# First transfers by k tile, products of constants ahead of the first projection, and the sum of squares one unit later

## What was changed

- The first x transfer (two k tiles) and the first weight unit are each cut in two, in the order x of k = 0, weights of k = 0, x of k = 1, weights of k = 1; the splits of ScalarE and VectorE for that unit are cut alike, and the products of k = 0 wait for the first halves alone. Then come the other x pairs with units 1 to 3.
- The small parameters go through ScalarE's queue. The other inputs (rgw, first, x_tok, gains) go behind unit 11 in place of unit 3.
- TensorE first multiplies ones by the identity WARM = 8 times, into a bank that is written anew later.
- mean_squares, the root and the reciprocal move from slot 2 to slot 3; the root's function table is loaded there, and the read of the first full group (F) follows the reciprocal.
- The combine of the first own slot moves from the middle of the slot behind it to that slot's end; a full group waits for the read of each bank of the group before it, not for all four.

```diff
@@ -58,7 +58,7 @@
 K_ORDER = (0, 4, 1, 5, 2, 6, 3, 7)
 W_RG, W_SQ, W_SK, W_SV, W_HQ, W_F, W_I, W_G = range(8)
 TOKENS_ON_PARTITIONS = (W_I, W_SV)
-S_MEAN = 2
+S_MEAN = 3
 
 
 SLOTS = []
@@ -106,6 +106,7 @@
 BANK = {S_HQ: 0, S_GATE[0]: 1, S_GATE[1]: 1, S_SQ: 0, S_G: 0, S_GATE[2]: 1, S_GATE[3]: 1, S_GATE[4]: 0, S_GATE[5]: 0}
 
 NEAR = 10
+WARM = 8
 RING = 4
 RAW_OWN = 11
 RAW = RAW_OWN + 1
@@ -284,6 +285,7 @@
         par_in, rgw_in, xo_got, gains_got, first_got = (
             sem(n) for n in ("par_in", "rgw_in", "xo_got", "gains_got", "first_got"))
         out_sent = sem("out_sent")
+        x_first, first_half, hi_first, lo_first = sem("x_first"), sem("first_half"), sem("hi_first"), sem("lo_first")
         const_ready = sem("const_ready")
         hi_act, lo_dve, lo_pool, unit_used = (sem(n) for n in ("hi_act", "lo_dve", "lo_pool", "unit_used"))
         act_step, dve_step, pool_step = sem("act_step"), sem("dve_step"), sem("pool_step")
@@ -358,15 +360,20 @@
                     sp.wait_ge(merged_ready, 2)
                 sp.dma_start(raw_tile(U), wu[U]).then_inc(raw_there(U)[0], 16)
 
-            sp.dma_start(par[:], par_in_).then_inc(par_in, 16)
-            for q in range(4):
+            for k in range(2):
+                sp.dma_start(xin[:, k], xt[:, k]).then_inc(x_in[0] if k else x_first, 16)
+                sp.dma_start(raw_tile(0)[:, 512 * k:512 * k + 512], wu[0][:, 512 * k:512 * k + 512]).then_inc(
+                    raw_there(0)[0] if k else first_half, 16)
+            for q in range(1, 4):
                 sp.dma_start(xin[:, 2 * q:2 * q + 2], xt[:, 2 * q:2 * q + 2]).then_inc(x_in[q], 16)
                 load_unit(q)
+            for U in range(4, RAW):
+                load_unit(U)
             sp.dma_start(rgw, rgw_in_).then_inc(rgw_in, 16)
             sp.dma_start(first[:], first_in.partition_broadcast(P)).then_inc(first_got, 16)
             sp.dma_start(x_tok[:], xo_in).then_inc(xo_got, 16)
             sp.dma_start(gains[:], gains_in).then_inc(gains_got, 16)
-            for U in range(4, NU):
+            for U in range(RAW, NU):
                 load_unit(U)
             for half in range(2):
                 sp.wait_ge(y_done, half + 1)
@@ -501,9 +508,19 @@
                 mark(a_.activation(whi[:, F % RING], raw_tile(FULL_UNITS[F]), ACT.Copy), hi_act)
 
 
-            tables(SQRT_SET)
+            act.dma_start(par[:], par_in_).then_inc(par_in, 16)
+            tables(EXP_LN_SET)
             act.wait_ge(par_in, 16)
-            for q in range(KT // 2):
+
+            for k in range(2):
+                act.wait_ge(x_in[0] if k else x_first, 16)
+                mark(a_.activation(hhi[:, k], xin[:, k], ACT.Identity, scale=gain0[:, k:k + 1]), h_hi)
+                act.wait_ge(*(raw_there(0) if k else (first_half, 16)))
+                c = slice(512 * k, 512 * k + 512)
+                mark(a_.activation(whi[:, 0, c], raw_tile(0)[:, c], ACT.Copy), hi_act if k else hi_first)
+            for k in range(2):
+                mark(a_.activation(xsq[:, k], xin[:, k], ACT.Square), sq_done)
+            for q in range(1, KT // 2):
                 act.wait_ge(x_in[q], 16)
                 for k in (2 * q, 2 * q + 1):
                     mark(a_.activation(hhi[:, k], xin[:, k], ACT.Identity, scale=gain0[:, k:k + 1]), h_hi)
@@ -512,10 +529,12 @@
                 for k in (2 * q, 2 * q + 1):
                     mark(a_.activation(xsq[:, k], xin[:, k], ACT.Square), sq_done)
 
-            act.wait_ge(const_ready, 1)
-            act.wait_ge(ms_done, 1)
-            mark(a_.activation(rstd_row, pside[:], ACT.Sqrt, scale=1.0 / D, bias=epsb[:]), rs_ready)
-            mark(a_.activation(rstd_tok[:], pown[:, 1, 0:5], ACT.Sqrt, scale=1.0 / D, bias=epsb[:]), rs_ready)
+            def root_mean_squares():
+                tables(SQRT_SET)
+                act.wait_ge(const_ready, 1)
+                act.wait_ge(ms_done, 1)
+                mark(a_.activation(rstd_row, pside[:], ACT.Sqrt, scale=1.0 / D, bias=epsb[:]), rs_ready)
+                mark(a_.activation(rstd_tok[:], pown[:, 1, 0:5], ACT.Sqrt, scale=1.0 / D, bias=epsb[:]), rs_ready)
 
             def read_full(s):
 
@@ -608,8 +627,9 @@
                     softplus(0)
                 for F in split_units(s):
                     split_hi(F)
+                if s == S_MEAN:
+                    root_mean_squares()
                 if s == 2:
-                    tables(EXP_LN_SET)
                     step(a_.activation(ca, c_lam, ACT.Abs))
                     after()
                     step(a_.activation(ca, ca, ACT.Exp, scale=-1.0))
@@ -785,7 +805,6 @@
 
 
             dve.wait_ge(par_in, 16)
-            todo = list(range(RING))
 
             def add_square(k):
                 dve.wait_ge(sq_done, k + 1)
@@ -797,8 +816,13 @@
                 dve.wait_ge(h_hi, k + 1)
                 mark(v.scalar_tensor_tensor(hlo[:, k], xin[:, k], gain0[:, k:k + 1], hhi[:, k].bitcast(F32),
                                             ALU.mult, ALU.subtract), h_lo)
-                if k % 2 == 0:
-                    split_lo(todo.pop(0))
+                if k < 2:
+                    c = slice(512 * k, 512 * k + 512)
+                    dve.wait_ge(*((hi_act, 1) if k else (hi_first, 1)))
+                    mark(v.tensor_tensor(wlo[:, 0, c], raw_tile(0)[:, c], whi[:, 0, c].bitcast(F32), ALU.subtract),
+                         lo_dve if k else lo_first)
+                elif k % 2 == 0:
+                    split_lo(k // 2)
                 elif k >= 3:
                     if k > 3:
                         add_square(k - 3)
@@ -810,9 +834,6 @@
                                xsq[:, 0:1, PREV:S].to_broadcast((P, 2, OWN))), sq_added)
             mark(v.tensor_tensor(hown[:], xin[:, :, PREV:S], gain0.unsqueeze(2).to_broadcast((P, KT, OWN)),
                                  ALU.mult), own_ready)
-            dve.wait_ge(rs_ready, 2)
-            mark(v.reciprocal(rstd_tok[:], rstd_tok[:]), rstd_ready)
-            mark(v.reciprocal(rstd_row, rstd_row), rstd_ready)
             step(v.memset(rg_xp[:, :, 0:3], 0.0))
 
             def read_full(s):
@@ -882,9 +903,6 @@
 
             MIDDLE = [r for r in range(1, 7) if S_LEVEL[r] in S_LEVEL[r + 1:]]
             for s in range(S_TAIL):
-
-                if s == S_F + 3:
-                    read_full(s)
                 if s and SLOTS[s - 1][:2] == ("full", W_SK) and SLOTS[s - 1][4] == 3:
                     read_full(s - 1)
                 for r in range(7):
@@ -911,6 +929,11 @@
                     softplus_rest(0)
                 for F in split_units(s):
                     split_lo(F)
+                if s == S_MEAN:
+                    dve.wait_ge(rs_ready, 2)
+                    mark(v.reciprocal(rstd_tok[:], rstd_tok[:]), rstd_ready)
+                    mark(v.reciprocal(rstd_row, rstd_row), rstd_ready)
+                    read_full(S_F + 3)
 
 
                 if s == 4:
@@ -1068,17 +1091,20 @@
 
             def full_unit(what, U, u, mid):
                 group = FULL_SLOT.index(FIRST_SLOT["full", what])
-                wait_unit(U)
-                if u == 0 and group:
-
-                    pe.wait_ge(full_read, 4 * group)
+                if U:
+                    wait_unit(U)
                 for kk in range(2):
                     k = 2 * u + kk
+                    if U == 0:
+                        pe.wait_ge(*(lo_count(0) if kk else (lo_first, 1)))
                     if group == 0:
                         pe.wait_ge(h_lo, k + 1)
                     w = [x[:, FULL_INDEX[U] % RING, 512 * kk:512 * kk + 512] for x in (whi, wlo)]
                     h = [x[:, k] for x in (hhi, hlo)]
                     for j in range(4):
+                        if k == 0 and group:
+
+                            pe.wait_ge(full_read, 4 * (group - 1) + j + 1)
                         left, right = (h, w) if what in TOKENS_ON_PARTITIONS else (w, h)
                         left = [x[:, j * P:(j + 1) * P] for x in left]
                         mm(pacc[:, j], left[0], right[0], start=(k == 0), stop=False)
@@ -1243,11 +1269,14 @@
                     last = mm(pown[:, 1, j:j + 1], squares, ones[:, 0:1], start=True, stop=True)
                 last.then_inc(ms_done, 1)
 
+            pe.wait_ge(const_ready, 1)
+            for _ in range(WARM):
+                mm(pside[:, 0:P], ones[:], ident[:], start=True, stop=True)
             for s in range(S_TAIL):
                 kind, what, U0, n_units, u = SLOTS[s]
 
                 def mid():
-                    if s - 1 in OWN_INDEX:
+                    if s - 1 in OWN_INDEX and s - 1 != S_HQ:
                         combine_own(OWN_INDEX[s - 1])
                     if s == S_MEAN:
                         mean_squares()
@@ -1286,6 +1315,8 @@
                         if u == 1:
                             mid()
 
+                if s - 1 == S_HQ:
+                    combine_own(OWN_INDEX[S_HQ])
                 if s in S_GATES:
```

## The program it belongs to

```python
h = rms_norm(x, ln_gains[l, 0])
proj = h @ w_in[l]                       # 1024 x 7168
(rg_x, sb_q, sb_k, sb_v, hg_q, hg_f, hg_i, hg_g,
 gate_a, gate_b, gate_c) = jnp.split(proj, split_points, axis=-1)
y_a = rg_lru(causal_depthwise_conv(rg_x, ...), ...)
y_b = stick_breaking_attention(sb_q, sb_k, sb_v)
y_c = hgrn2_branch(hg_q, hg_f, hg_i, hg_g, ...)
merged = (sigmoid(gate_a) * (y_a @ w_branch[l, 0]) + sigmoid(gate_b) * (y_b @ w_branch[l, 1])
          + sigmoid(gate_c) * (y_c @ w_branch[l, 2]))
x = x + rms_norm(merged @ w_out[l], ln_gains[l, 1])
h2 = rms_norm(x, ln_gains[l, 2])
m = jnp.square(jax.nn.relu(h2 @ w_up[l])) @ w_down[l]
x = x + rms_norm(m, ln_gains[l, 3])
```

## The kernel as it stood

| | us |
|---|---|
| median of 3 runs | 322.36 (322.04 to 323.76) |
| the profiled execution, own time | 321.05 |
| its span on the slowest core | 318.6 |
| spans of the 8 cores | 314.7 to 318.6 |
| PE busy | 274.3 (86%) |
| ACT, DVE, POOL busy | 115.9, 109.1, 53.3 |
| moved by DMA | 77.61 MB, 244 GB/s over the span |

### One profiled run, no edit

The page is one execution under the profiler, slowest core; times in us unless marked ns, Lnnn a source line. Parts: engine busy times, 40 slices in busy tenths (PEclk is TensorE's granted clock), DMA queues, the critical chain, the costliest instruction groups (busy, mean ns, idle before and its releaser), DMA issues.

```text
span 318.5 us, 3802 instructions; the slowest of 8 cores (314.7 to 318.6 us)
## 1 busy us (share of the span) xinstructions
PE 274.3 (86%) x1244; PEld 158.5 (50%) x1244; DVE 109.1 (34%) x149; ACT 115.9 (36%) x171; POOL 53.3 (17%) x65
## 2 busy tenths in 40 slices
PE   0399999999998989999793999998769999996763
PEld 0386758858774336786572776336223333331110
DVE  0596798458666812100405800331231000000002
ACT  2781679940117226440599005942011111100001
POOL 2147521115114106132030000220000000000000
PEclk9999999999999999999998799999796999998998
DMA  6999989029406999940000979999999999999981
GB/s 147 322 352 333 334 237 302 25 90 266 173 0 164 308 338 339 337 169 0 0 2 0 337 256 250 333 324 346 335 356 286 319 344 353 331 335 302 340 323 42
DMA packets 21763, 77.61 MB, mean 244 GB/s; under 512 B 2672, under 2 KB 2928, under 8 KB 21744
## 3 DMA queue, kind: packets, MB, share of 16 engines
q1 hardware_dynamic: 21744, 77.37, 75.1%
HBM read 77.10 MB, written 0.26 MB: 243 GB/s over the span
## 4 chain that ended last, share of the span: by engine, by line
PE 59%; DMA 12%; ACT 10%; SPq 8%; issue 5%; DVE 5%; DVEq 0%; ACTq 0%
PE pown L1107 19%; PE pacc L1084 9%; PE pacc L1086 9%; PE pacc L1085 9%; SPq L359 7%; DMA raw<-in_wu 6%; DMA arena<-in_wu 6%; PE pown L1142 2%; ACT whi L501 2%; PE pown L1097 1%; PE pside L1232 1%; PE pacc L1208 1%; PE pacc L1219 1%; PE pside L1179 1%; PE pside L1160 1%
## 5 line engine op out<-in xcount | busy, mean ns | idle before, releaser
L1084 PE MATMUL pacc<-hhi,whi 128*128 128x512 f32 x96 | 39.5, 412 | 14.3 <-DVE wlo L783 14.3
L1086 PE MATMUL pacc<-hhi,wlo 128*128 128x512 f32 x96 | 38.0, 395 | 0.0
L1085 PE MATMUL pacc<-hlo,whi 128*128 128x512 f32 x96 | 37.9, 395 | 0.0
L1084 PE MATMUL pacc<-whi,hhi 128*128 128x512 f32 x64 | 26.7, 418 | 2.1 <-DVE arena L830 2.1
L1084 PEld LDWEIGHTS pacc<-hhi,whi 128*128 128x128 f32 x96 | 18.4, 192 | 19.8 <-issue 16.3
L390 POOL TENSOR_TENSOR wlo<-raw,whi 128x1024 fp32r<-128x1024 f32 x8 | 19.5, 2435 | 47.2 <-ACT whi L501 47.2
L783 DVE TENSOR_TENSOR wlo<-raw,whi 128x1024 fp32r<-128x1024 f32 x10 | 14.8, 1478 | 33.3 <-ACT whi L501 33.3
L1086 PE MATMUL pacc<-whi,hlo 128*128 128x512 f32 x64 | 25.9, 405 | 0.0
L1085 PE MATMUL pacc<-wlo,hhi 128*128 128x512 f32 x64 | 25.9, 405 | 0.0
L1051 DVE TENSOR_TENSOR arena<-pacc,gains 128x512 f32<-128x512 f32 x1 | 0.7, 692 | 67.4 <-ACT arena L759 67.4
L501 ACT ACTIVATE whi<-raw 128x1024 fp32r<-128x1024 f32 x18 | 18.9, 1053 | 11.5 <-DMA raw<-in_wu 9.2
(11 more groups left out here) (213 smaller groups left out, 393.0 us busy)
## 6 DMA issues: line engine op xcount, KB each, us to landing
raw<-in_wu SPq DMA_DIRECT2D x76, 512.0 KB, 14.1
arena<-in_wu SPq DMA_DIRECT2D x35, 512.0 KB, 18.2
late<-in_wu SPq DMA_DIRECT2D x28, 512.0 KB, 17.6
arena<-in_xt SPq DMA_DIRECT2D x4, 512.0 KB, 10.2
gains<-in_gains SPq DMA_DIRECT2D x1, 768.0 KB, 14.7
arena<-in_rgw SPq DMA_DIRECT2D x1, 512.0 KB, 12.6
gates<-in_wu SPq DMA_DIRECT2D x1, 512.0 KB, 19.0
x_tok<-in_xo SPq DMA_DIRECT2D x1, 256.0 KB, 12.0
```

The source lines that it names most:

```text
L1084: mm(pacc[:, j], left[0], right[0], start=(k == 0), stop=False)
L1085: mm(pacc[:, j], left[0], right[1], start=False, stop=False)
L1086: last = mm(pacc[:, j], left[1], right[0], start=False, stop=(k == KT - 1))
```

## On the chip

Faster: a run takes 1.1% less time than it did.

| | before | changed |
|---|---|---|
| median of 4 runs, us | 322.51 (322.04 to 323.76) | 318.83 (317.45 to 321.08) |
| ratio | 1 | 0.9886, 95% interval 0.9858 to 0.9915 |
| span of the slowest core in the profiled execution, us | 318.6 | 316.8 |

The kernel before ran again beside both rounds of experiments, with 317.45 and 317.25 us, so spans of different rounds can be compared to some 0.2 us.

The account below looks back on a forecast made before the run. TensorE and what feeds it pace the start, and the whole program hangs on TensorE's progress. Gains of 3.1 + 1.0 + 0.8 + 0.8 - 0.9 = 4.8 us give 322.4 - 4.8 = 317.6 us, range 315.3 to 320.6.

Parts of the forecast that it names:

- the third k tile: At the start: the 25th product begins at about 15.8 us, when GpSimd's wlo comes, in place of 18.89; 3.1 us gained.
- the squares: In slot 2: moved one unit later they are ready before TensorE; 1.0 us idle and perhaps half of 1.7 us gained.
- The eight products: Ahead of the first product (estimated near 7 us): run before it, they should have the clock up at about 9 us.
- The next group isn't held: Behind the first own slot: the 3.31 us reciprocal ends before that slot does, so the next group doesn't wait.
- the 0.8 us of the combine: At the first own slot's combine: its wait of 0.78 us goes, counted as 0.8 us gained.
- The drop of the clock in the new wait: In the third k tile's front: the wait can lower the clock again, costing 1 to 2 us, half likely.

## Afterwards

### Why the time came out as predicted, and where the sum did not hold

Stations below are mean starts over the 8 cores of one profiled execution: the third k tile (the 25th product), the second full group (the stretch of full slots behind the first own slot) and the transposes of oc_t, which release the late weight loads. Spans are medians over the cores with a mean clock above 0.93.

**The time.** Forecast were 317.6 us, 4.8 us less than before; measured were 318.83 us, ratio 0.9886 (0.9858 to 0.9915), 3.7 us less. The median span fell by 4.0 us (317.3 to 313.25). Main cause: TensorE comes through the first 50 us some 4 us sooner, because its third k tile starts 3.0 us earlier (19.66 to 16.66), and what is left of the program hangs on it. The second full group moved from 42.71 to 39.60 us, its second unit from 50.23 to 46.04, and the transposes from 173.51 to 169.31.

**The parts, against the forecast.** Up to the third k tile 3.0 us were gained (forecast 3.1). From there to the second full group the sum had 0.9 us net, 1.8 for the squares less 0.9 for the clock; measured was 0.1 (23.05 us before, 22.94 changed). In the unit behind it, where the combine lies, 1.1 us were gained (7.52 to 6.44; forecast 0.8). The total is near since the gain that failed to come in the middle was small beside the first, and the time is 1.2 us above the forecast.

**The third k tile, forecast 3.1 us earlier: right in mechanism, with some luck in the size.** GpSimd's split of the second unit holds it on five of eight cores (waits of 0.3 to 1.5 us). That split ended 0.4 us earlier, as forecast (16.61 to 16.21 on the mean). But the third k tile started at 16.66, not 15.8, and the kernel before stood at 19.66 on the mean, not at the 18.89 of the page's core; the two misses, 0.9 and 0.8 us, cancel. With the first x pair and unit in whole transfers again and the parameters ahead of them in the same queue, the third k tile started at 19.76 us and the median span was 315.7 us, 2.4 us more than changed. In the time of the slowest core that kernel lost only some 0.7 us against the changed one (ratio 0.9906 against 0.9886), which the intervals don't separate. Halves and parameters weren't put back one by one; the parameters' place is worth 0.42 us at the issue.

**The eight products, counted on for the clock: no gain is seen.** The first product came at 8.64 us, not near 7. On four of eight cores it began at full pace (0.23 us apart), and on two of these the pace fell to 0.43 us after a few products. Without the eight products all cores began at 0.43 us, yet the third k tile started at 16.69 us, in place of 16.66, and the median span was 312.95 us, in place of 313.25. What the faster products win, the wait for the second unit takes back. The prediction saw that wait, and had no gain for faster products in its sum; it did not say that the products are then without use.

**The squares, forecast as two small gains (1.0 us of idle time, half of 1.7 us of clock): this step was wrong.** The terms were read from the one core on the page. On the eight cores of the kernel before the idle time was 0 to 2.1 us, 0.68 us on the mean, and only that one core had its clock lowered in that stretch. Core 2, with 2.08 us of idle time, kept a clock of 1.00 (a window's row; the figure behind the brackets is the clock):

```profile
28.29 1.10 PE L1240 MATMUL pside<-arena,ones 128*128 128x512 f32 x2 [2.08 <-DVE qb L809]
```
```profile
28.00:34.00 6.00, 5.71 (x29) 4.62 (x30) 3.31 (x4) 1.79 (x3) 4.22 (x12) 1.00 1.02 350
```

And the terms don't add: the squares come from ScalarE and VectorE at 27 to 29 us, whatever TensorE does. With the sum of squares put back into slot 2 and all else changed, TensorE idled 3.15 us ahead of it, the granted clock behind it was 0.50, and the spans rose to 318.75 us, 1.3 us above the kernel before. So the move is worth 5.5 us beside the earlier transfers, since without it those gain nothing and lower the clock as well. What it gave in the changed kernel was taken back there by a new wait of 0.3 us on the mean for the first read, and on cores 6 and 7, whose granted clock was 0.81 from 24 to 32 us (1.00 on cores 4 and 5), by 2.1 us each between the third k tile and the first own slot; what lowered it isn't shown.

**The order of the other inputs had no term in the sum.** It carries the later root: ScalarE splits units 8, 9 and 10 ahead of it. With these 1.5 MB put back ahead of unit 4 the second full group waited 4.4 to 6.5 us for the first read, 8 to 13 products behind it ran at half pace on every core, and the span was 320.85 us, 7.6 us more.

**"The next group isn't held" was wrong by a little, and the 0.8 us of the combine were only part of their item.** In the changed kernel three of eight cores wait 0.4 to 1.55 us for the first bank read behind the reciprocal. With the old combine and the old wait for all four banks the hold was 1.47 us on the mean and the combine's wait 0.8 us, and the span was 316.3 us, 3.1 us more. The wait by bank is what hides the later reciprocal; the prediction gave it nothing.

**The drop of the clock in the new wait, priced at 0.9 us (1 to 2 us, half likely): right in size, too likely.** In the first profile of the changed kernel the products behind waits of 0.3 to 1.5 us for the second unit go on 0.23 us apart. In a second profile of it one core of eight waited 1.87 us, and eight products behind that ran at half pace, 1.6 us in all. Over the 16 cores that is 0.1 us on the mean.

**The wait by bank gains nothing at the last full group.** TensorE's waits for the transposes' input, on the page's cores before and changed:

```profile
PE pside L1198 <- DVE arena L1012: 5.5, 1, 5.5
```
```profile
PE pside L1224 <- DVE arena L1035: 7.2, 1, 7.2
```

The last full group no longer waits 2.1 us for four reads but 0.3 for one, and the time comes back as a longer wait for the chain on ScalarE and VectorE ahead of the transposes: 5.4 us on five cores and 3.8 on three, where the products of that group had run at half pace, became 7.2 on all.

### What to carry to other kernels

An item that TensorE reaches earlier than its input is ready turns the gain into idle time, and here some 3 us of it halved the clock behind as well: when the start is pulled in, look for the next thing with a fixed time of its own and move it back. What was moved back must then be freed of what it newly stands behind, here the splits on ScalarE (by the order of transfers) and the read of all banks (by a wait for each bank). Read a wait on all cores before it gets a price: the page's core had a drop of the clock that the seven others had not, and a start 0.8 us ahead of the mean. Where a faster producer feeds a wait for something else, as the eight products did, look first at what ends that wait.

### What the runs showed of the hardware

The granted clock takes two levels in most stretches here, 1.00 (2.4 GHz) and 0.50 (1.2 GHz), and the wait ahead of a stretch did not settle which alone. In the changed kernel the first product stood behind 1.4 to 2.9 us of idle time after the eight products. On four cores (1.53, 1.53, 2.43 and 2.67 us) it began at full pace; on the latter two the clock fell while TensorE was at work (0.58 and 0.50 from 10 to 12 us). On the other four (1.37, 1.54, 2.62 and 2.86 us) it began at half pace; no row shows whether the eight products had raised the clock there. Nor do the rows show it where the first product came behind 3.98 us and began at half pace.

With the clock up before, over all profiles of the changed kernel and its variants: ahead of the third k tile ten waits of 1.04 to 1.56 us were followed by full pace, and five of 1.87 to 2.71 us by eight or nine products at half pace. At the second full group 2.21 us on one core were not followed by a fall and 2.26 us on another were. The 3.25 us ahead of the squares lowered the clock to 0.50 (36.03 is the first row at full pace again).

A third level, 0.81, stood on cores 6 and 7 of the changed kernel from 24 to 32 us, with 1.00 on cores 4 and 5 of the same die; products were then 0.26 us apart.

The pace of the products at either level was 0.43 and 0.23 us. The Trainium skill, "TensorE: Matmul & The Clock Gate", Part 1 (Wait — 56ns, not 53.3ns?), has 426.7 and 215.7 ns between starts of 512 columns at 1.2 and 2.4 GHz; the trace agrees at the lower level and lies about 12 ns above at the upper (12.20 to 15.62 us in the timeline without the eight products holds 15 steps, 0.228 us each).

The parameters on ScalarE's queue let the first x transfer be issued at 1.07 us in place of 1.49. The Trainium skill, "DMA: Bandwidth & Descriptors", Issuing engines are not separate DMA queues, says that another issuing engine saves only the time of the issue. The trace shows that saving, 0.42 us; no run moved the parameters alone, so what it is worth at the first product isn't shown.
